# Turning the down-projection slabs of the third feed-forward and rearranging the first pair and the tail of a two-block fp32 kernel

### What is the reference?

```python
def first_block(x, ...):
    h = x
    h = h + 0.5 * swiglu(rmsnorm(h, ffn1_norm), ffn1_w_gate, ffn1_w_up, ffn1_w_down)   # first feed-forward
    ...                                                                               # mixer 1
    h = h + 0.5 * swiglu(rmsnorm(h, ffn2_norm), ffn2_w_gate, ffn2_w_up, ffn2_w_down)   # second feed-forward
    return rmsnorm(h, final_norm)

def second_block(x, ...):
    h = concatenate([meta, x])
    ...                                                                               # mixer 2
    u = rms_norm(h, ffn_pre_g)
    gt, up = split(u @ w_ffn_in, 2)
    h = h + rms_norm((silu(gt) * up) @ w_ffn_out, ffn_post_g)                          # third feed-forward
    return h[:, N_META:, :]
```

### What was edited?

In the third feed-forward the down slabs are turned: tokens are the stationary operand (128 of them), weights are the moving one (256 columns), and the result lands tokens-by-features in banks 4 to 7, so that the tail needs no transposes of it. Each `w_hi`/`w_lo` slot gets 64 more words; the slabs that move in this stage start 64 bytes lower than the others. Six `settling` matmuls stand ahead of one gate slab of the stage. The tail squares each bank with an accumulated sum, multiplies it by the gains (loaded as a row broadcast to all partitions), and ends each token half by itself. In the first feed-forward the loads of `ws` and the meta tokens come later, two of the eight blocks of squares are summed on VectorE, two of four copies into `h` go to ScalarE, the split of slab 3 comes before the root and the reciprocal, and the small vectors are computed later.

```diff
-        w_hi = sb("w_hi", [P, RING, SLAB], F32R)
-        w_lo = sb("w_lo", [P, RING, SLAB], F32R)
+        w_hi = sb("w_hi", [P, RING, 64 + SLAB], F32R)
+        w_lo = sb("w_lo", [P, RING, 64 + SLAB], F32R)
...
             if J == PAIRS * f:
-                return strided((a_hi, a_lo)[part][:] if f == 0 else (x_hi, x_lo)[part], 1040 if f == 0 else 272, [304 if f == 0 else 368, 2], [1, SEQ])
+                return strided((a_hi, a_lo)[part][:] if f == 0 else (x_hi, x_lo)[part], (1040, 272, 272)[f], [(304, 368, 320)[f], 2], [1, SEQ])
             c = 2 * (J % 2)
+            if f == 2:
+                return strided((x_hi, x_lo)[part], X_ROW * (4 + c) + 16, [X_ROW, 2], [1, SEQ])
...
+        def moving_weights(n):
+            j = n - N_FFN[2]
+            return j >= 4 and j % 3 == 1 or j == FFN_SLABS - 1
+
+        def slot(w, n):
+            c = 0 if w is stage else 48 if moving_weights(n) else 64
+            return w[:, n % RING, c:c + SLAB]
...                                              # loads, first feed-forward
                 load(2, cols(wg, 256))
-                sp.dma_start(ws, a["gmlp_w_s"][0].rearrange("g i j -> i g j")).then_inc(s["ws_loaded"], 16)
-                sp.dma_start(meta_tok[0:META, :], a["meta_tokens_2"]).then_inc(s["meta_loaded"], 16)
                 for J in range(1, PAIRS):
...
+                    if J == 3:
+                        sp.dma_start(ws, a["gmlp_w_s"][0].rearrange("g i j -> i g j")).then_inc(s["ws_loaded"], 16)
+                        sp.dma_start(meta_tok[0:META, :], a["meta_tokens_2"]).then_inc(s["meta_loaded"], 16)
...                                              # GpSimd
-            sum_squares(ssx, sq, "sq_done", 0, DC - 2)
+            sum_squares(ssx, sq, "sq_done", 0, DC - 4, "ss_first")
...
-            pool.wait_ge(s["mean_done"], 6)
-
+            pool.wait_ge(s["xlo_done"], 40)
+            k = VEC["ffn_post_g_2"]
+            nc.gpsimd.dma_start(pgb, vec_d[k:k + DC, :].rearrange("r p -> (r p)").partition_broadcast(P)).then_inc(s["pg_loaded"], 16)
...                                              # ScalarE, ffn
-                split_hi(n + 3)
+                if f:
+                    split_hi(n + 3)
                 silu(J0)
                 split_hi(n + 4)
                 hidden_hi(J0, n + 1)
+                if f == 0:
+                    for b in (1, 2):
+                        nc.scalar.copy(h[:, 2 * b:2 * b + 2, :].rearrange("p c t -> p (c t)"), ps[:, 4 + b, :]).then_inc(s["h_new"], 1)
...
             load_table(ACT.Sqrt)
+            split_hi(3)
             root(1, ps[:, 7, 0:SEQ], loaded=True)
...                                              # ScalarE, tail
                 nc.scalar.activation(sq[:, 2 * b:2 * b + 2, :].rearrange("p c t -> p (c t)"), ps[:, 4 + b, :],
-                                     ACT.Square).then_inc(s["ysq_done"], 1)
-                for c in range(2):
-                    nc.scalar.activation(yg[:, 2 * b + c, :], ps[:, 4 + b, SEQ * c:SEQ * c + SEQ], ACT.Copy,
-                                         scale=pg[:, 2 * b + c:2 * b + c + 1]).then_inc(s["yg_done"], 1)
-            root(7, token_means(), rcol[:, 0, 0:2], loaded=True)
+                                     ACT.Square, accum_out=small[:, 32 + b:33 + b]).then_inc(s["ysq_done"], 1)
+                if b % 2:
+                    i = b // 2
+                    act.wait_ge(s["ysum_done"], i + 1)
+                    nc.scalar.activation(rcol[:, 0, i:i + 1], small[:, 40 + i:41 + i], ACT.Sqrt, scale=1.0 / D, bias=eps[:]).then_inc(s["y_std"], 1)
...                                              # VectorE, ffn
-                split_lo(n + 3)
+                if f:
+                    split_lo(n + 3)
                 up_out(J0, n + 1, first=True)
                 hidden_both(J0)
+                if f == 0:
+                    split_lo(n + 4)
                 hidden_lo(J0)
-                split_lo(n + 4)
+                if f:
+                    split_lo(n + 4)
...                                              # VectorE, before the first feed-forward
             tokens_in(3)
+
+            seq(nc.vector.tensor_tensor(ss[:, 1, X0:], sq[:, 4, :], sq[:, 5, :], ALU.add))
+            dve.wait_ge(s["ss_first"], 1)
+            nc.vector.tensor_tensor(ss[:, 0, X0:], ss[:, 0, X0:], ss[:, 1, X0:], ALU.add).then_inc(s["ss_ready"], 1)
             split_lo(2)
-            for b in range(3):
-                tokens_in(b)
...                                              # small vectors: moved into ffn(0), after split_lo(n + 10)
+            tokens_in(0)
+            split_lo(3)
...                                              # VectorE, tail
+            dve.wait_ge(s["pg_loaded"], 16)
             for i in range(NT):
                 for b in range(2):
-                    dve.wait_ge(s["yg_T"], 1)
+                    j = 2 * i + b
+                    dve.wait_ge(s["ysq_done"], j + 1)
+                    if b:
+                        nc.vector.tensor_tensor(small[:, 40 + i:41 + i], small[:, 31 + j:32 + j], small[:, 32 + j:33 + j],
+                                                ALU.add).then_inc(s["ysum_done"], 1)
+                    nc.vector.tensor_tensor(yp[:, j, :], ps[:, 4 + j, :], pgb[:, 512 * b:512 * b + 512], ALU.mult).then_inc(s["y_scaled"], 1)
+                dve.wait_ge(s["y_std"], i + 1)
+                nc.vector.reciprocal(rcol[:, 1, i:i + 1], rcol[:, 0, i:i + 1]).then_inc(s["y_rec"], 1)
+                dve.wait_ge(s["y_rec"], i + 1)
+                dve.wait_ge(s["hT_copied"], i + 1)
+                for b in range(2):
+                    j = 2 * i + b
+                    dve.wait_ge(s["y_scaled"], j + 1)
                     o = out_tok[:, i, 512 * b:512 * b + 512]
-                    nc.vector.scalar_tensor_tensor(out=o, in0=ps[:, 2 * i + b, :], scalar=rcol[:, 1, i:i + 1], in1=o,
+                    nc.vector.scalar_tensor_tensor(out=o, in0=yp[:, j, :], scalar=rcol[:, 1, i:i + 1], in1=o,
                                                    op0=ALU.mult, op1=ALU.add).then_inc(s["out_copied"], 1)
...                                              # TensorE, down_slab
+                if f == 2:
+
+                    order = [(k, t, q) for t in range(NT) for q in range(4) for k in range(2)] if last_one else \
+                        [(k, t, q) for k in range(2) for t in range(NT) for q in range(4)]
+                    for k, t, q in order:
+                        tt, c = slice(P * t, P * t + P), slice(256 * q, 256 * q + 256)
+                        last = products(ps[:, 4 + 2 * t + q // 2, 256 * (q % 2):256 * (q % 2) + 256], hh[:, k, tt], hl[:, k, tt], wh[:, k, c], wl[:, k, c],
+                                        first and k == 0 and q % 2 == 0, last_one and k == 1, skip=True)
+                        if last_one and k == 1 and (t, q) in ((0, 1), (0, 3), (1, 1)):
+                            last.then_inc(s["y_bank"], 1)
+                    last.then_inc(s["slab_used"], 1)
+                    return
...                                              # TensorE, gate of ffn
-                    feature_slab(m, outs, ffn_input(f), it=it, parts_base=base if first else None)
+                    feature_slab(m, outs, ffn_input(f), it=it, parts_base=base if first else None, settle=f == 2 and J == J0 + 2 and it is None)
...                                              # TensorE, tail: mean matmuls and 16 transposes of yg removed
```

More of the change, by code:

```diff
@@ L109 @@
 y_bank gate_scaled silu_done up_scaled hidden hid_hi_done hid_lo_done evac
-hT_T hT_copied yg_done ysq_done yg_T out_copied
+msum_ready ss_first hT_T hT_copied ysq_done y_scaled ysum_done y_std y_rec pg_loaded out_copied
 dve_chain dve_chain2 pool_chain
@@ L251, in program @@
         mg = view(0, DC, SEQ)
-        yg = view(4096, DC, SEQ)
+        yp, pgb = view(4096, 4, 512), view(6144, D)
         K0 = P + META
@@ L301, in up @@
             return n if it is None else it * per + n
+        def moving_weights(n):
[4 more added lines that the diff above has]
+            return w[:, n % RING, c:c + SLAB]
         def wview(w, n, k, width=None):
-            v = w[:, n % RING, :] if width is None else w[:, n % RING, 0:k * width]
+            v = slot(w, n) if width is None else slot(w, n)[:, 0:k * width]
             return v.rearrange("p (k c) -> p k c", k=k)
@@ L1064, in seq, with sum_squares @@
                 pool.wait_ge(s["pool_chain"], chain[0])
-            def sum_squares(dst, src, done, base, chunks=DC):
+            def sum_squares(dst, src, done, base, chunks=DC, ready="ss_ready"):
                 pool.wait_ge(s[done], base + 1)
@@ L1075, in sum_squares @@
                         seq(last)
-                last.then_inc(s["ss_ready"], 1)
+                last.then_inc(s[ready], 1)
             ssx = ss[:, 0, X0:]
@@ L1182, in split_hi @@
                 if it is None and n == N_MIX2 + 2:
-                    o = w_hi[:, n % RING, 0:D].rearrange("p (k two c) -> p k two c", k=DC, two=2)
```

(31 more changed lines are left out.)

### What did one profiled run look like?

How to read it: one execution, slowest core, us unless ns; L and a number is a source line. 1 busy time by engine, 2 the same in 40 slices (tenths; PEclk the granted TensorE clock), 3 DMA queues, 4 the chain that set the end, 5 groups by cost and what they waited for, 6 DMA issues and landing times.

```text
span 1025.1 us, 20152 instructions
## 1 busy us (share of the span) xinstructions
PE 1015.8 (99%) x8773; PEld 999.3 (97%) x8773; DVE 697.2 (68%) x692; ACT 519.3 (51%) x585; POOL 98.6 (10%) x92
## 2 busy tenths in 40 slices
PE   8999999999999999999999999999999999999997
PEld 8999999999999999999999989999999999999997
DVE  5765555777777875565679876697758777656563
ACT  6543444536637554444456576544545555434344
POOL 3000000300110200000012400110006320000000
PEclk9999999999999999999999999999999999999999
DMA  9756656475454665656555463334534537565541
GB/s 305 238 175 198 203 194 203 152 228 162 159 165 165 206 203 186 202 188 205 166 173 170 141 204 123 125 124 127 163 123 165 179 110 245 166 205 185 192 155 42
DMA packets 148240, 179.92 MB, mean 176 GB/s; under 512 B 3981, under 2 KB 135298, under 8 KB 148178
## 3 DMA queue, kind: packets, MB, share of 16 engines
q1 hardware_dynamic: 147504, 177.55, 53.8%
q0 software_dynamic: 400, 1.33, 0.5%
q10 hardware_dynamic: 274, 0.13, 0.0%
HBM read 177.95 MB, written 1.05 MB: 175 GB/s over the span
## 4 chain that ended last, share of the span: by engine, by line
PE 96%; DVE 1%; POOL 1%; ACT 1%; DMA 0%; issue 0%; DVEq 0%; ACTq 0%; POOLq 0%
PE ps L1566 30%; PE ps L1567 29%; PE ps L1568 29%; PE ps L1986 1%; POOL ss L1073 1%; DMA ar<-in_vectors_dram 0%; PE ps L1932 0%; PE ps L1936 0%; PE ps L1990 0%; PE ps L2031 0%; PE ps L1960 0%; PE ps L1814 0%; PE ps L1802 0%; PE ps L1946 0%; PE ps L1931 0%
## 5 line engine op out<-in xcount | busy, mean ns | idle before, releaser
L1363 DVE TENSOR_TENSOR w_lo<-stage,w_hi 128x2048 fp32r<-128x2048 f32 x164 | 379.0, 2313 | 176.4 <-ACT w_hi L1187 176.2
L1566 PE MATMUL ps<-x_hi,w_lo 128*128 128x256 f32 (+1 forms) x1480 | 414.6, 280 | 0.0
L1568 PE MATMUL ps<-x_hi,w_hi 128*128 128x256 f32 (+1 forms) x1480 | 411.6, 278 | 0.0
L1567 PE MATMUL ps<-x_lo,w_hi 128*128 128x256 f32 (+1 forms) x1480 | 411.5, 278 | 0.0
L1187 ACT ACTIVATE w_hi<-stage 128x2048 fp32r<-128x2048 f32 x164 | 312.5, 1907 | 160.7 <-PE ps L1568 160.0
L1566 PE MATMUL ps<-a_hi,w_lo 128*128 128x256 f32 (+1 forms) x1112 | 308.7, 278 | 0.3 <-DVE a_lo L1369 0.3
L1568 PE MATMUL ps<-a_hi,w_hi 128*128 128x256 f32 (+1 forms) x1112 | 307.5, 276 | 0.0
L1567 PE MATMUL ps<-a_lo,w_hi 128*128 128x256 f32 (+1 forms) x1112 | 307.4, 276 | 0.0
L1566 PEld LDWEIGHTS ps<-x_hi,w_lo 128*128 128x128 f32 x1480 | 278.3, 188 | 4.6 <-issue 3.3
L1568 PEld LDWEIGHTS ps<-x_hi,w_hi 128*128 128x128 f32 x1480 | 278.4, 188 | 0.0
L1567 PEld LDWEIGHTS ps<-x_lo,w_hi 128*128 128x128 f32 x1480 | 278.2, 188 | 0.1
(11 more groups left out here) (313 smaller groups left out, 820.4 us busy)
## 6 DMA issues: line engine op xcount, KB each, us to landing
stage<-in_w_in_dram SPq DMA_DIRECT2D x36, 1024.0 KB, 5.3
stage<-in_ffn_w_down_dram SPq DMA_DIRECT2D x22, 1024.0 KB, 5.0
stage<-in_w_ffn_in_dram SPq DMA_DIRECT2D x22, 1024.0 KB, 5.1
stage<-in_ffn_w_gate_dram SPq DMA_DIRECT2D x21, 1024.0 KB, 5.3
stage<-in_ffn_w_up_dram SPq DMA_DIRECT2D x21, 1024.0 KB, 5.3
stage<-in_w_ffn_out_dram SPq DMA_DIRECT2D x11, 1024.0 KB, 4.9
stage<-in_w_gate_dram SPq DMA_DIRECT2D x8, 1024.0 KB, 5.7
stage<-in_w_out_dram SPq DMA_DIRECT2D x8, 1024.0 KB, 5.1
```

Source lines behind the costliest of these rows:

```text
L1363: nc.vector.tensor_tensor(o, i, b.bitcast(F32), ALU.subtract).then_inc(s["lo_ready"], 1)
L1566: nc.tensor.matmul(o, wl, xh, start=start, stop=False, skip_group_check=skip)
L1567: nc.tensor.matmul(o, wh, xl, start=False, stop=False, skip_group_check=skip)
L1568: return nc.tensor.matmul(o, wh, xh, start=False, stop=stop, skip_group_check=skip)
```

### What were the times without the change?

| | us |
|---|---|
| median of 3 runs | 1025.53 (1025.31 to 1026.41) |
| profiled execution, its own time | 1026.78 |
| profiled execution, span | 1025.1 |
| PE busy | 1015.8 (99% of the span) |
| DVE busy | 697.2 (68%) |
| ACT busy | 519.3 (51%) |
| POOL busy | 98.6 (10%) |
| chain that ended last, share on PE | 96% |

### What happened to the run time?

The edit hardly moved the run time (-0.27%).

| | before | after |
|---|---|---|
| median, us | 1025.54 (1025.0 to 1026.41) | 1022.96 (1022.51 to 1023.65) |
| ratio after / before | | 0.9973, 95% interval 0.9965 to 0.9981 |
| profiled execution, span | 1025.1 | 1021.8 |
| PE busy | 1015.8 | 1014.1 |
| DVE, ACT, POOL busy | 697.2, 519.3, 98.6 | 696.5, 518.0, 96.0 |

The kernel became 2.6 us faster. The profiled execution of before took 1026.78 us, 1.2 us more than its median, and that of after 1023.59 us, 0.6 us more, so the 3.3 us between the two spans is not all owed to the change.

The account below looks back on a forecast made before the run. The prediction took TensorE as the bound where the change acts. Gains of 1.3 us at the start and 2.6 us at the end, less 0.7 us for settling, made 3.2 us: 1022.3 us, range 1020.6 to 1026.0 us.

Parts of the forecast that it names:

- the tail: From the last matmul to the kernel's end: first token half finished during the slab, 5.6 us instead of 8.2, gain 2.6 us.
- the settling matmuls: Third feed-forward: the six added matmuls were to cost 0.7 us.
- the steps that remain for the second token half: After the last matmul: square 0.60, tiny add 0.17, product 0.69, reciprocal 0.17, two scale-adds 1.37, together 3.0 us.
- The middle: Third feed-forward: turned slabs have as many matmuls (48 each) and were expected to hold 276 ns a matmul.
- The side that it feared: Third feed-forward: streaming weights puts the whole stage at 281 ns, 7.9 us, ending at 1030.2; slower by over 0.2%: chance 0.13.
- the slower turned slabs: Third feed-forward: only the eleven turned slabs at 281 ns, costing 2.6 us and ending at 1024.9 us.
- The head: First norm's mean of squares: two of six channel blocks leave GpSimd, removing TensorE's 1.3 us wait; gain 1.3 us.
- a safeguard: First feed-forward: moving split 3 ahead of the reciprocal keeps the third slab in time although everything is 1.3 us earlier.

### Why was the prediction right, and which of its steps missed?

**The main cause is the tail.** The change cuts the stretch from the last matmul to the end from 8.2 to 5.5 us. These 2.7 us are the one large gain; the medians show 2.6 us for the whole change (1025.54 to 1022.96 us), since the settling matmuls take 0.7 us back and about 0.6 us come from elsewhere. The prediction had listed the steps that remain for the second token half (square, small sum, product, reciprocal, two scale-adds) at 3.0 us by durations of like operations before; 3.0 us was measured. The size came out right with a path that is not quite the one listed: VectorE works almost without a gap behind the last matmul on two products (0.68 us each), the small sum, the reciprocal and the scale-adds, and the square (0.60 us) with its accumulator read, which the list left out like the root, runs beside the first product. As a square and a product are about as long, the sum did not suffer; that part is luck. The gain holds because turned slabs leave tokens on the partitions, so that a whole token half can be squared, scaled and added while TensorE still works on the other. With VectorE held until the last matmul, everything else left as changed, the kernel took 1025.86 us against 1026.08 of before (ratio 0.9999, interval 0.9989 to 1.0009): the gain was gone. So the gain is the overlap of the first half's tail with the last slab; the transposes were dropped in this kernel too, and that alone gave nothing that the medians show.

**The settling matmuls.** The prediction charged 0.7 us. They took 0.71 us in the trace, and without them the kernel took 1022.23 us, 0.7 us less; from the end of mixer 2 to the end it was 194.4 us instead of 195.1. That step was right, and they bring nothing back here: the turned slab ahead of them was already at the short distance.

**The middle.** The prediction expected the turned slabs to stay at 276 ns, that is 113.3 ns from one matmul to the next. They did. The side that it feared is real, though it names another cause: with the moving weights not 64 bytes lower, the ten turned slabs ran at 119.8 ns from matmul to matmul and the kernel took 1026.55 us, no faster than before (ratio 1.0009, interval 1.0000 to 1.0018). The slabs between them stayed at 113.3 ns, so the loss does not spread. The prediction treated the level as chance and did not connect the offset with it; without those 64 bytes nothing would have been left of the gain. That the level held is therefore a result of the offset, and the prediction had it right without the reason. It had priced the slower turned slabs at 1024.9 us (5 ns a matmul); the loss was 6.5 ns a matmul.

**The head: the term that missed.** The prediction read a wait of 1.3 us of TensorE for GpSimd and booked 1.3 us of gain. Three things were wrong with that.
- The wait came from one profiled execution, which at 1026.78 us was 1.2 us above the median. In a second profiled execution of the same kernel it was absent. It stood where GpSimd's last add started just after a VectorE split: 2.84 us instead of about 0.78.
- When it is absent, TensorE waits instead 1.2 us for the split of slab 3. A wait added to VectorE to prevent the collision left the time as it was (1025.99 against 1026.08 us). The change removes both waits, since it also splits slab 3 earlier; the prediction had named that move only as a safeguard. Counted from TensorE's first slab (9.9 us before, 9.5 in the second execution, 9.5 after), the first down slab starts 1.4 us earlier after the change than in the first execution of before, and 0.8 us earlier than in the second.
- What is gained by 34 us is not kept in full, and the medians do not show it at all with the head alone. With the head's changes alone the kernel took 1025.76 us against 1025.52, and with everything but the head 1023.53 us against 1022.96 for the whole, two comparisons that give the head -0.2 and +0.6 us. The interval of the first (0.9989 to 1.0007) allows a gain of 1.1 us at most, so the 1.3 us are outside it, and a gain of nothing is inside.

**Where the head's gain goes.** From the first down slab to the end of mixer 2, TensorE runs the same instructions in all kernels. It took 792.6 and 792.4 us in the two executions of the kernel before. The two rows that bound the stretch, in the first of them:

```profile
35.27 0.28 PE L1566 MATMUL ps<-a_hi,w_lo 128*128 128x256 f32 x1
...
827.82 0.50 PE L2139 MATMUL ps<-ones,ss 128*128 128x2 f32 x4
```

After the change it took 793.1 us. Three more kernels that do not differ from the changed one before the third stage took 792.6 us (settling left out), 793.5 (no 64-byte offset) and 793.95 (VectorE held in the tail). So 1.4 us of scatter arises with the same code, by slabs that run at 113.3 or at 117.8 ns in the mixers. With the head alone changed it was 794.2 us. The same rows of the changed kernel, and those with only the settling left out:

```profile
33.54 0.28 PE L1598 MATMUL ps<-a_hi,w_lo 128*128 128x256 f32 x1
...
826.65 0.50 PE L2183 MATMUL ps<-ones,ss 128*128 128x2 f32 x4
```

```profile
33.17 0.28 PE L1598 MATMUL ps<-a_hi,w_lo 128*128 128x256 f32 x1
...
825.73 0.50 PE L2183 MATMUL ps<-ones,ss 128*128 128x2 f32 x4
```

Whether the earlier head makes the longer distance more frequent stays open. Kernels with the changed head took 792.6 to 794.2 us for the stretch; those with the old head took 792.4, 792.6, 792.7 (before with the wait added to VectorE) and 793.2 us (everything but the head). That leans to yes, but it is one or two traces of each.

**The sum.** From the end of mixer 2 to the end of the kernel all four traces with the old third stage and tail took 197.2 us, and the two with the new ones 195.1 us: 2.1 us, of which the tail is 2.7, the settling -0.7 and the first down slab of the stage 0.16 (5.60 us before, 5.44 after). This part does not scatter. What stands ahead of it does: mixer 2 ended between 826.7 and 827.8 us in the traces with the old head and between 825.7 and 827.7 us in those with the new one. Tail 2.7 and settling -0.7 leave 0.6 us of the 2.6 for the head and all the rest, which is also what separates the whole (1022.96 us) from the kernel without the head's changes (1023.53 us). The prediction had 2.6 - 0.7 + 1.3 = 3.2, so its 1022.3 us was 0.7 us too low. The tail and the settling came out as booked, so the miss is the head's 1.3 us; how much of the 0.6 us that is left belongs to the head, and how much to the scatter of the mixers, is not shown.

### What carries over to other kernels?

Where TensorE is busy to the end, look at what stands in a row behind the last matmul, and choose the layout of the last product so that part of the output is complete, reductions included, before the slab ends. A wait that one profiled execution shows is worth what the next wait behind it leaves; compare the profiled execution's own time with the median before a 1 us wait is booked as a gain. When operands change their roles (stationary and moving), measure the distance from one matmul to the next and try a small shift of the start address: here 64 bytes decided between 113.3 and 119.8 ns.

### What did the runs show of the hardware?

- The start address of the moving operand changes the pace of TensorE at full granted clock: 48 matmuls of 128x256 took 5.44 us with the moving weights 64 bytes lower and 5.75 us without. Both operands are float32 data in the same slots; why is not shown.
- The same instructions run at 113.3 ns or 117.8 ns from one matmul to the next in one or another execution, with no wait shown and a mean granted clock of 0.997 to 0.999. After the 16 transposes at the end the last slab was at 117.8 ns before and after.
- A GpSimd add of 128x256 took 0.78 us with VectorE idle and 2.84 us when it started 0.04 us after a VectorE subtraction of two SBUF operands (2.29 us); it ended 0.6 us after the subtraction. In a second execution the add started 0.2 us first and stayed short, and the subtraction took 2.67 us. The Trainium skill ("Advanced Engine Details and Errata", section "GPSIMD Details") says that GpSimd shares a read and a write interface with VectorE and conflicts with its instructions that have two SBUF inputs. The trace agrees.
- The accumulated sum of a ScalarE square costs a separate read of 0.19 us after the 0.60 us of the square; a sum of two such columns on VectorE costs 0.16 us.
